# The norms between the second block's matrix stages, taken stream by stream: latents first, then context

### What is the reference?

```python
for layer in range(DEPTH):
    need_ctx = layer < DEPTH - 1
    hx = modulate(rmsnorm(x, norm1_g[layer]), sh1, sc1)
    hc = modulate(rmsnorm(ctx, norm1_g[layer]), csh1, csc1)
    mx, mc = hybrid_mixer(hx, hc, w_in[layer], ...)
    x = x + g1 * (mx @ w_out[layer])
    hx = modulate(rmsnorm(x, norm2_g[layer]), sh2, sc2)
    x = x + g2 * squared_relu_mlp_2(hx, w_mlp1[layer], w_mlp2[layer])
    if need_ctx:
        ctx = ctx + cg1 * (mc @ w_out[layer])
        hc = modulate(rmsnorm(ctx, norm2_g[layer]), csh2, csc2)
        ctx = ctx + cg2 * squared_relu_mlp_2(hc, w_mlp1[layer], w_mlp2[layer])
return rmsnorm(x, final_g)
```

### Which lines change?

In the second block, the last weight block ahead of a two-stream norm does all its products for the latents, then those for the context, with the latents' sums of squares between the context's two pairs of tiles. The norm takes the latents' root and eight tiles, then the context's root and eight tiles. The first weight block behind the norm is also split in two uses, and each waits only for its own stream's tiles. The context's squares get buffers of their own (`SQC`) where they used `TMP`. In the second layer the first block behind the norm has latents only. The core of the diff:

```diff
+    def by_stream(i, ms, segs):
+
+        return [feat(i, ms, [s]) for s in segs]
+
     def mlp(w1, w2, segs):
         f1, f2 = {}, {}
 
         def up(j):
-            f1[j] = [feat(block(w1, 0, 8, 512 * j + 256 * b, 256), two(b), segs) for b in range(2)]
+            f1[j] = []
+            for b in range(2):
+                i = block(w1, 0, 8, 512 * j + 256 * b, 256)
+                f1[j] += by_stream(i, two(b), segs) if (j, b) == (0, 0) else [feat(i, two(b), segs)]
 
         up(0)
         for j in range(8):
             if j < 7:
                 up(j + 1)
-            f2[j] = [feat(block(w2, 4 * j, 4, 512 * b, 512), list(range(4 * b, 4 * b + 4)), segs) for b in range(2)]
+            f2[j] = []
+            for b in range(2):
+                i, ms = block(w2, 4 * j, 4, 512 * b, 512), list(range(4 * b, 4 * b + 4))
+                f2[j] += by_stream(i, ms, segs) if (j, b) == (7, 1) else [feat(i, ms, segs)]
...
-        U.rg[l] = [feat(bl[b], two(b), segs) for b in range(2)]
+        U.rg[l] = by_stream(bl[0], [0, 1], segs) + [feat(bl[1], [2, 3], segs)]
...
-        U.out2[l] = [feat(block(w, 4, 4, 512 * b, 512), list(range(4 * b, 4 * b + 4)), segs) for b in range(2)]
+        U.out2[l] = [feat(block(w, 4, 4, 0, 512), [0, 1, 2, 3], segs)] + by_stream(block(w, 4, 4, 512, 512), [4, 5, 6, 7], segs)
...
+        def stream_by_stream(us, x, ready_k, key, segs):
+
+            feature(us[0], x, ready_k)
+            for s, (t0, n) in enumerate(segs[1:]):
+                feature(us[s + 1], x, ready_k, us[s + 1].pairs[0:1])
+                last_sums(key, [(s, segs[s][1])])
+                feature(us[s + 1], x, ready_k, us[s + 1].pairs[1:2])
+            last_sums(key, [(len(segs) - 1, segs[-1][1])])
...
-        def normed(key, streams=1):
-            return lambda kk: [("nlo", key, kk, s) for s in range(streams)]
+                if j == 7 and key != "mix1":
+                    stream_by_stream(f2[j][1:], tiles.HID[j % 2], hidden, key, segs)
+                    modulate()
+
+        def normed(key):
+            return lambda kk, ss: [("nlo", key, kk, s if key != "mem" else 0) for s in ss]
...
-            roots([((key, s), ps[:, 0:n], 128, s, ("sumsq", (key, s), 7)) for s, (ps, n, t0, sh) in enumerate(streams)], 1.0 / D)
-            for label in hr_free:
-                act.wait_ge(*label)
-            for k in range(8):
-                for s, (ps, n, t0, sh) in enumerate(streams):
-                    j = (k * len(streams) + s) % 2
+            for s, (ps, n, t0, sh) in enumerate(streams):
+                roots([((key, s), ps[:, 0:n], 128, s, ("sumsq", (key, s), 7))], 1.0 / D)
+                for label in hr_free:
+                    act.wait_ge(*label)
+                for k in range(8):
+                    j = k % 2
...
-            newton([((key, s), ps[:, 0:n], RS[s][:, 0:n]) for s, (ps, n, t0, src, g, sh) in enumerate(streams)], 1.0 / D)
-            seq = [(k, s) for k in range(8) for s in range(len(streams))]
-            for label in lo_free:
-                dve.wait_ge(*label)
+            seq = [(k, s) for s in range(len(streams)) for k in range(8)]
...
+                if k == 0:
+                    if x > 0:
+                        low(x - 1)
+                    newton([((key, s), ps[:, 0:n], RS[s][:, 0:n])], 1.0 / D)
+                    for label in lo_free if x == 0 else ():
+                        dve.wait_ge(*label)
...
-            for k in range(1, 6):
-                for s, n in enumerate(segs):
-                    if k == 1:
-                        pl.wait_ge("square", (key, s), 0)
-                    else:
-                        pl.wait_ge("added", (key, s), k - 1)
-                    pl.wait_ge("square", (key, s), k)
-                    pl.tensor_tensor(RS[s][:, 0:n], RS[s][:, 0:n], (SQ, TMP)[s][k % 2][:, 0:n], ALU.add).then_inc(
-                        "added", (key, s), k)
+            for k, s in [(k, s) for k in (1, 2, 3) for s in range(len(segs))] + [(k, s) for s in range(len(segs)) for k in (4, 5)]:
```

More of the change, by code:

```diff
@@ L145, in __init__ @@
         self.bank, self.ps, self.t0, self.n, self.opens = bank, ps, t0, n, opens
+        self.s = int(t0 >= S)
 class Tile:
@@ L462, in program @@
     FF1, FF2 = ff_area(S, True), ff_area(S + C, False)
+    SQC = [place([128, C], F, D1 + 49152 + 1024 * i) for i in range(2)]
     ar = Area(D1)
@@ L603, in feature @@
             wv = weights(u)
+            ss = [v.s for v in u.tiles[0].views]
             for pair in u.pairs if pairs is None else pairs:
                 for kk in range(u.kc):
-                    for label in ready_k(kk):
+                    for label in ready_k(kk, ss):
                         pe.wait_ge(*label)
@@ L626, in tokens @@
                 for kk in range(8):
-                    for label in ready_k(kk):
+                    for label in ready_k(kk, [int(t.m > 3)]):
                         pe.wait_ge(*label)
@@ L647, in last_sums @@
         def last_sums(key, segs):
-            for s, n in enumerate(segs):
+            for s, n in segs:
                 opening(6 + s)
@@ L652, in last_sums @@
                 pe.matmul(P[6 + s][:, 0:n], cst("ones"), RS[s][:, 0:n], True, False)
-            for s, n in enumerate(segs):
                 for k in (6, 7):
                     pe.wait_ge("square", (key, s), k)
-                    pe.matmul(P[6 + s][:, 0:n], cst("ones"), (SQ, TMP)[s][k % 2][:, 0:n], False, k == 7).then_inc("sumsq", (key, s), k)
+                    pe.matmul(P[6 + s][:, 0:n], cst("ones"), (SQ, SQC)[s][k % 2][:, 0:n], False, k == 7).then_inc("sumsq", (key, s), k)
                 free[6 + s] = [("eb" if key in ("xat0", "xat1") else "rs", (key, s))]
+        def stream_by_stream(us, x, ready_k, key, segs):
[5 more added lines that the diff above has]
+            last_sums(key, [(len(segs) - 1, segs[-1][1])])
         def head_sum(key, bank, ones_, n, rows_, bufs):
@@ L713, in project_out @@
         def project_out(us, x, ready_k, key=None, segs=()):
[L715 to L718, removed]
+            if key is None:
+                for u in us:
+                    feature(u, x, ready_k)
+            else:
+                feature(us[0], x, ready_k)
+                stream_by_stream(us[1:], x, ready_k, key, segs)
         def feed_forward(ff, tiles, x, ready_k, key, segs, l=None):
@@ L742, in up @@
                     if l is not None and u is f1[0][0]:
-                        last_sums(f"ff{l}", segs)
+                        last_sums(f"ff{l}", [(0, S)])
                     modulate()
@@ L749, in feed_forward @@
                     up(j + 1)
-                for u in f2[j]:
-                    feature(u, tiles.HID[j % 2], lambda kk: [("hidden", key, j, kk, si) for si in range(len(segs))])
+                hidden = lambda kk, ss: [("hidden", key, j, kk, s) for s in ss]
+                for u in f2[j][0:1 if j == 7 and key != "mix1" else 2]:
+                    feature(u, tiles.HID[j % 2], hidden)
                     modulate()
-            if key != "mix1":
-                last_sums(key, segs)
-        def normed(key, streams=1):
-            return lambda kk: [("nlo", key, kk, s) for s in range(streams)]
+                if j == 7 and key != "mix1":
[3 more added lines that the diff above has]
+            return lambda kk, ss: [("nlo", key, kk, s if key != "mem" else 0) for s in ss]
         pe.wait_ge("mem_in")
@@ L894, in tensor @@
         project_out(U.mix_out[0], E0.M,
-                    lambda kk: [("mixed", kk)] if kk < 4 else [("ol", "mla", kk - 4, a) for a in range(2)])
+                    lambda kk, ss: [("mixed", kk)] if kk < 4 else [("ol", "mla", kk - 4, a) for a in range(2)])
         def memory_attention(l):
@@ L901, in memory_attention @@
                 if b == 0:
-                    last_sums(f"xat{l}", [S])
+                    last_sums(f"xat{l}", [(0, S)])
                 else:
@@ L915, in memory_attention @@
                       lambda h, m: (0, 128, 2 * h + m), MA.SB, MA.PT, lambda h, part: None)
-            project_out(U.mo[l], MA.M, lambda kk: [("ol", key, kk // 2, kk % 2)])
-            feed_forward(U.ff[l], FF1, HR1, normed(f"ff{l}"), "mix1" if l == 0 else "n1_0", [S], l)
+            project_out(U.mo[l], MA.M, lambda kk, ss: [("ol", key, kk // 2, kk % 2)])
+            feed_forward(U.ff[l], FF1, HR1, normed(f"ff{l}"), "mix1" if l == 0 else "n1_0", lat, l)
         memory_attention(0)
@@ L924, in tensor @@
             if b == 0:
-                last_sums("mix1", [S])
+                last_sums("mix1", [(0, S)])
             if b == 2:
@@ L993, in tensor @@
                 neighbour_transposes(h, 3)
-        project_out(U.mix_out[1], O1.M, lambda kk: [("ol", "na", 2 * kk), ("ol", "na", 2 * kk + 1)])
+        project_out(U.mix_out[1], O1.M, lambda kk, ss: [("ol", "na", 2 * kk), ("ol", "na", 2 * kk + 1)])
         memory_attention(1)
@@ L1023, in hybrid_tensor @@
         nkey, segs, tasks = f"n1_{l}", segs_of(l), ret_tasks(l)
```

(81 more changed lines are left out.)

### What did one profiled run look like?

How to read it: one execution, slowest core, us unless ns; L and a number is a source line. 1 busy time by engine, 2 the same in 40 slices (tenths; PEclk the granted TensorE clock), 3 DMA queues, 4 the chain that set the end, 5 groups by cost and what they waited for, 6 DMA issues and landing times.

```text
span 3635.2 us, 42169 instructions
## 1 busy us (share of the span) xinstructions
PE 3455.9 (95%) x17456; PEld 2750.8 (76%) x17456; DVE 2014.6 (55%) x3705; ACT 1205.8 (33%) x2017; POOL 226.8 (6%) x314
## 2 busy tenths in 40 slices
PE   7989999999989999998999889999998998799998
PEld 6647688887867688887986567888886885478886
DVE  5564587896664578884125675333335235664334
ACT  5353432225453332223112233332333212243332
POOL 0200000001040000000000001000001000000000
PEclk9999999999999999999999799999999999889999
DMA  5302144442212154443210021122122310113331
GB/s 169 103 18 92 63 157 152 162 139 87 75 29 81 53 168 162 154 147 128 80 62 28 9 80 47 59 60 68 59 66 80 112 59 30 41 58 95 98 97 58
DMA packets 210011, 317.00 MB, mean 87 GB/s; under 512 B 5304, under 2 KB 154426, under 8 KB 208540
## 3 DMA queue, kind: packets, MB, share of 16 engines
q1 hardware_dynamic: 194012, 243.00, 20.8%
q0 software_dynamic: 15808, 71.31, 5.8%
HBM read 300.66 MB, written 14.49 MB: 87 GB/s over the span
## 4 chain that ended last, share of the span: by engine, by line
PE 88%; DVE 8%; ACT 3%; issue 1%; DMA 0%; SPq 0%; DVEq 0%; ACTq 0%
PE ps L94 87%; DVE t L115 4%; ACT t L100 3%; DVE t L107 2%; PE ps L97 1%; DVE t L111 1%; DVE t L125 0%; DVE t L121 0%; DVE ps L115 0%; DVE t L118 0%; DVE ps L107 0%; DMA t<-in_mem 0%; DVE t L112 0%; ACT L100 0%; DMA t<-in_ctx 0%
## 5 line engine op out<-in xcount | busy, mean ns | idle before, releaser
L94 PE MATMUL ps<-t,t 128*128 128x512 f32 (+6 forms) x17040 | 3401.5, 364 | 148.1 <-DVE t L115 67.6
L94 PEld LDWEIGHTS ps<-t,t 128*128 128x128 f32 (+3 forms) x17040 | 2700.6, 189 | 822.8 <-issue 168.6
L100 ACT ACTIVATE t<-t 128x1024 fp32r<-128x1024 f32 (+5 forms) x1158 | 819.5, 742 | 1256.6 <-PE ps L94 924.3
L107 DVE TENSOR_TENSOR t<-t,t 128x1024 fp32r<-128x1024 f32 (+6 forms) x790 | 724.6, 947 | 581.0 <-ACT t L100 575.3
L100 ACT ACTIVATE t<-ps 128x512 f32<-128x512 f32 (+7 forms) x442 | 222.5, 529 | 805.9 <-PE ps L94 767.5
L115 DVE SCALAR_TENSOR_TENSOR t<-t,t,t 128x256 f32<-128x256 f32 (+3 forms) x927 | 437.7, 535 | 13.6 <-ACT t L100 7.3
L107 DVE TENSOR_TENSOR t<-ps,t 128x512 f32<-128x512 f32 (+4 forms) x293 | 188.8, 661 | 206.1 <-PE ps L94 144.0
L115 DVE SCALAR_TENSOR_TENSOR t<-ps,t,t 128x512 f32<-128x512 f32 (+1 forms) x252 | 154.6, 661 | 254.6 <-PE ps L94 234.4
L107 POOL TENSOR_TENSOR t<-t,t 128x64 f32<-128x64 f32 (+1 forms) x208 | 143.4, 713 | 1721.1 <-ACT t L100 1576.0
L118 DVE COPY t<-ps 128x256 f32<-128x256 f32 (+3 forms) x162 | 73.0, 479 | 278.3 <-PE ps L94 259.7
L100 ACT ACTIVATE t<-t,t 128x512 fp32r<-128x512 f32 (+3 forms) x160 | 96.0, 603 | 194.0 <-DVE t L107 127.9
(11 more groups left out here) (33 smaller groups left out, 295.9 us busy)
## 6 DMA issues: line engine op xcount, KB each, us to landing
t<-in_w_ff SPq DMA_DIRECT2D x64, 1024.0 KB, 5.3
t<-in_w_mlp SPq DMA_DIRECT2D x64, 1024.0 KB, 5.4
t<-in_ada_w POOLq DMA_DIRECT2D x48, 1024.0 KB, 5.8
t<-in_w_in SPq DMA_DIRECT2D x30, 1024.0 KB, 5.3
t<-in_w_qkv_o SPq DMA_DIRECT2D x12, 1024.0 KB, 5.1
t<-in_w_mem_kv SPq DMA_DIRECT2D x8, 1024.0 KB, 7.1
t<-in_w_mem_q SPq DMA_DIRECT2D x8, 1024.0 KB, 5.1
t<-in_w_mem_o SPq DMA_DIRECT2D x8, 1024.0 KB, 5.1
```

Of the source, the lines that this page charges most:

```text
L94: return Issued(self, self.e and self.e.matmul(o, l, r, start=start, stop=stop, skip_group_check=True))
L100: return Issued(self, self.e and self.e.activation(o, i, f, **kw))
L107: return Issued(self, self.e and self.e.tensor_tensor(o, a, b, op))
```

### What were the times without the change?

| what | us |
|---|---|
| time, median of 3 runs | 3641.97 (3641.76 to 3644.4) |
| span of the profiled execution (its own time is not listed) | 3635.2 |
| TensorE busy | 3455.9 (95%) |
| VectorE busy | 2014.6 (55%) |
| ScalarE busy | 1205.8 (33%) |
| GpSimd busy | 226.8 (6%) |
| in the chain that ended last: TensorE, VectorE, ScalarE | 88%, 8%, 3% |
| one VectorE step of a refinement, 512 and 256 tokens | 0.69 to 0.70, 0.42 to 0.43 |
| ScalarE's logarithm, 512 and 256 tokens | 0.67 to 0.69, 0.47 |

### What did the forecast say?

Bound by the norm's chain (sums, root, refinement, sixteen tiles, next conversion), not TensorE; 1 to 1.5 us at the second layer, about +1 at the first, +2 at the feed-forward, sum about +4: 3645.5 us, range 3636 to 3652.

### Did it help?

Change in run time: +0.17%.

| | kernel before | changed kernel |
|---|---|---|
| median of 21 runs each, us | 3640.92 (3636.89 to 3646.11) | 3645.62 (3643.58 to 3654.6) |
| ratio to before, 95% interval | | 1.0017 (1.0012 to 1.0023) |
| time of the profiled execution, us | not listed | 3648.84 |
| its span, us | 3635.2 | 3647.0 |
| mean granted TensorE clock in it | 0.971 | 0.968 |

The change costs some 5 us: 4.7 us between the medians, and 4.4 to 8.4 us by the interval of the ratio. The two spans differ by 11.8 us, more than the medians do, so the two traces can't be compared by their ends. They are compared here joint by joint, each between two instructions that both kernels have.

What follows compares the result with a forecast made beforehand.

Steps and rivals of the forecast that it cites:

- the norm's tiles and the conversion behind them hold TensorE: Joint into the second layer: tiles run 2790.19 to 2809.44, conversion ends 2812.26, only then TensorE starts its second block.
- the early sums: Joint into the second layer: latents' sums, about 2.6 us, delay the last eviction to 2783.8; latents' tiles start 1.4 us earlier.
- splitting the products costs next to nothing: Split weight blocks on TensorE: narrow products alone take 0.13 us, a mixed pair 2 x 0.177.
- the context's root and refinement: Between the two streams' norm tiles, uncovered: about 2.4 us plus some refilling, so tiles and conversion end 1 to 1.5 us later.
- About +1 us ahead of the first layer: Norm before the first layer: the change was expected to cost about +1 us.
- +2 us ahead of the MLP: Feed-forward's joint: +2 us, since the next block now uses the banks of the latents' half.
- The joint into the second layer: Norm into the second layer: tiles end 1 to 1.5 us later, and so does the conversion of the next weight block.
- The way to the other side: Latents' root hides under context's products, context's root under VectorE's last tiles; each joint gives back 3 us, 3633 us; faster 0.15.

### Why the prediction held

A joint is here the stretch around one of the three norms that have two streams: ahead of the first layer, ahead of the first layer's MLP, and into the second layer.

Forecast were 3645.5 us, about 4 us above the kernel before, and within 0.2%. Measured were 3645.62, 4.7 us above a median of 3640.92, ratio 1.0017 (1.0012 to 1.0023). The direction, the small size and most of the chain were right. That the forecast lies within 0.2 us of the median is in part luck: the joint into the second layer was priced 2 us too low, because a fall of TensorE's clock was left out, and the joint ahead of the MLP got its 2 us for a reason that the trace doesn't bear out.

The main cause of the measured outcome: at the joint into the second layer the first weight block now needs the latents alone and ends early, while the conversion of the second block is still queued behind the context's tiles on ScalarE and VectorE. TensorE waits 9.0 us there (1.1 us before) and runs part of the next block at its lower clock (0.80 granted on average, against 1.00 before), so the second block takes 13.14 us in place of 10.80. With the conversion moved between the two streams' tiles, the wait and the slow clock went, the joint took 9.0 us less and the kernel 3631.25 us (5 us of that gain are beyond the joint and stay open). With the second layer's norm alone put back to both roots first and the streams in turn, the joint took 58.83 us, as the kernel before (58.85), against 61.91 in the changed one, and the kernel 3642.07 us.

Point by point:

- That the norm's tiles and the conversion behind them hold TensorE, and that starting a block earlier buys nothing unless the tiles end earlier: right. In the changed kernel TensorE's second block starts 0.72 us later, as the tiles' end does (0.73).
- That the early sums save about as much as they cost, because ScalarE and VectorE take the latents' root only behind the context's last tiles: right. Forecast was a last eviction 2.6 us later and a first tile 1.4 us earlier; measured 2.37 later and 1.53 earlier. With the weight blocks ahead of the norms made whole again, the first tile started after 24.42 us where the changed kernel has 24.39.
- That splitting the products costs next to nothing by itself: the kernel with these blocks whole bears it out for the blocks ahead of the norms (3645.23 against 3645.62 us).
- That the context's root and refinement, now between the streams, end the tiles 1 to 1.5 us later: the mechanism was right, the size too high. The root's stall on VectorE is 1.85 us (the last latent tile ends at 2811.65, the first context tile starts at 2813.49), and with the refilling the tiles take 21.51 us from the first start to the last end where they took 19.25, 2.26 us more. Forecast were 2.4 us and some refilling; the tiles end 0.73 us later.
- About +1 us ahead of the first layer: measured +0.93.
- +2 us ahead of the MLP, because the next block uses the banks of the latents' half: the trace shows +1.95, but not for that reason. TensorE waits 1.85 us there for the conversion on VectorE and then has no gap in which it could wait for a bank. Part of the +1.95 is clock and not the change: the kernel with the second block converted between the streams and the one with the second layer's norm in turn have the same instructions at this joint and took 73.10 us in place of 74.62, only 0.43 more than before. The granted clock was 0.90 over 35 us of it in the latter and 0.80 in the changed kernel. So these are two readings of the same code, 0.4 and 1.95 us. Of the changed kernel and its four edits two show the slower form (20.4 us between the joint's two conversions) and three the faster (18.9 us), with one trace each; what the joint costs on average isn't shown.
- The joint into the second layer was forecast at about +1 us, with the tiles' end as its only term. It is +3.06 us: 0.72 for the tiles and 2.34 for the lower clock behind the wait. The longer wait and its clock are the step that was missing from the forecast.

The three joints sum to 0.93 + 0.43 + 3.06 = 4.4 us with the lower reading at the MLP and to 5.9 us with the higher. The measured 4.7 us between the medians, and the 4.4 to 8.4 us of the ratio's interval, don't tell the two apart. The 11.8 us between the two profiled spans are not the price of the change: 4.6 us stand there before any changed instruction has run.

The way to the other side, that the latents' root hides under the context's products and each joint gives back 3 us, needs an edit that the change lacks: with the latents' root placed ahead of the context's second pair of tiles on both engines, the tiles started 3.24 us earlier and the kernel took 3639.93 us, 5.7 less than the changed one and level with the one before (ratio 0.9988 to 1.0006). The 3633 us of that rival weren't reached by it, as the long wait ahead of the second block stayed (7.62 us).

### What carries over to other kernels?

When a stage is reordered so that one stream is ready early, follow each in-order engine to see what still stands ahead of the early result: here the root stood behind the other stream's tiles, and the next block's conversion behind the whole norm, so that being early bought only a longer wait. The Trainium skill's page "Perfetto Trace Analysis", section "Optimization Strategy", advises to find the gap, see what ends it and make that start sooner. Here it was the wait of 9.00 us released by a conversion that led to the edit which took the time to 3631.25 us. Compare two traces between instructions that both have, not by their spans, when the difference is a few us.

### What was not expected of the hardware?

A block of products that TensorE finishes early can make the next one dearer: 48 equal products took 10.80 us to their eviction behind a wait of 1.1 us (the kernel before) or 1.6 us (the second layer's norm with its streams in turn). They took 13.14 us behind 9.00 us (the changed kernel), 12.98 behind 7.62 (the latents' root early) and 12.62 behind 7.99 (the weight blocks ahead whole). So the price is some 1.8 to 2.3 us, and among these three it doesn't follow the length of the wait.

The same instructions don't always get the same clock. Here is the stretch around the MLP's joint in the changed kernel, and then in the one with the second layer's norm in turn; both have the same code there. The columns are the stretch, its length, the busy time of PE, PEld, DVE, ACT and POOL with their instructions, the granted clock, the DMA share and GB/s:

```profile
2236.00:2271.00 35.00, 27.47 (x127) 22.88 (x128) 28.69 (x50) 21.74 (x38) 0.00 (x0) 0.80 0.11 31
```

```profile
2223.00:2258.00 35.00, 27.59 (x136) 22.44 (x137) 28.68 (x50) 21.72 (x38) 0.00 (x0) 0.90 0.11 31
```

The clock is 0.80 in the one and 0.90 in the other. It is worth 1.5 us at this one joint (74.62 and 73.10 us), a third of the 4.7 us between the medians, and it is why one trace of each kernel can't give the MLP's joint a price.
